# Twenty of the feed-forward down groups by seven products instead of eight, with their convolutions one pair later

## The edit

For the first ten of the twelve groups of each layer, a block of down weights (two outputs by two hidden tiles) is multiplied on two thirds of the tokens by seven products of sums (P1 to P7) and on the last third plainly (e1, e2): 33 matmuls for two outputs, where there were 36. Sums of the block's tiles (T1 to T4) are made on GpSimd by three operations, then split into high and low on ScalarE and GpSimd, as one more block ("T") in the same four slots. Sums of the hidden tiles are made on VectorE, and their lows on VectorE and GpSimd. What was added to x in one operation of 1056 columns per output is read from PSUM in 13 smaller ones (READS) per half group. The convolution, GELU and product of a pair move behind the next pair's start on VectorE, and the copies of the convolution's tails move from VectorE to ScalarE. The last two groups of a layer stay as they were.

```diff
+DOWN_STEPS = (("P1", 0), ("P5", 0), ("P2", 0), ("e2", 0), ("P6", 0), ("e1", 0), ("P1", 1), ("P3", 0), ("P5", 1),
+              ("P7", 0), ("P2", 1), ("P6", 1), ("e2", 1), ("P4", 0), ("P7", 1), ("P3", 1), ("e1", 1), ("P4", 1))
+READS = (("R1", 0), ("R2", 0), ("R6", 0), ("R1", 1), ("R3", 0), ("R4", 0), ("R2", 1), ("R6a", 1), ("R4", 1),
+         ("R3", 1), ("R5", 0), ("R6b", 1), ("R5", 1))
+DOWN = dict(P1=(("B11", "A11"),), P5=(("T1", "S1"),), P2=(("B21", "A12"),), P6=(("T2", "S2"),), P3=(("B22", "S4"),),
+            P7=(("T3", "S3"),), P4=(("T4", "A22"),), e2=(("B12", "E0"), ("B22", "E1")), e1=(("B11", "E0"), ("B21", "E1")))
...
         if half_down(f):
-            down((f - 2) // 2, half_outs(f))
+            g, i = group_of(f)
+            steps.extend((s, g, i + n) for s, n in DOWN_STEPS)
+            for n in range(2):
+                ops.extend((("d", g, i + n), ("T", g, i + n)))
...
-        end = ("d", op[1], 2 * op[2] + 1) if op[0] == "d" else (done_at(*op), op[1])
+        if op[0] == "T" or op[0] == "d" and op[1] < GROUPS - 2:
+            end = "P4" if op[0] == "T" else "P3", op[1], op[2]
+        else:
+            end = ("d", op[1], 2 * op[2] + 1) if op[0] == "d" else (done_at(*op), op[1])
...
+            def first_row(l, g, half):
+                cols = slice(half * T // 2, (half + 1) * T // 2)
+                pool.wait_ge(*FS[l].at("r_hi", 3 * g + 1))
+                pool.tensor_tensor(HLO[:, 0, cols], Z[2][:, cols], HHI[:, 0, cols].bitcast(F32), ALU.subtract
+                                   ).then_inc(FS[l]["r0_lo"], 1)
+            def down_sums(l, g, i):
+                w, n, op = raw(("d", g, i)), 12 * g + 3 * i, ("d", g, i)
+                wait_low(pool, l, op)
+                pool.tensor_tensor(w[:, 0:2, :], w[:, 1:3, :], w[:, 0:2, :], ALU.subtract).then_inc(FS[l]["t_sum"], 1)
+                pool.wait_ge(*FS[l].at("t_sum", n + 1))
+                pool.tensor_tensor(w[:, 2, :], w[:, 2, :], w[:, 0, :], ALU.subtract).then_inc(FS[l]["t_sum"], 1)
+                pool.wait_ge(*FS[l].at("t_sum", n + 2))
+                pool.tensor_tensor(w[:, 3, :], w[:, 3, :], w[:, 2, :], ALU.subtract).then_inc(FS[l]["t_sum"], 1)
...
                     if not on_dve(op):
                         low(l, op, op_hi(op), op_lo(op))
+                    if op[0] == "d" and op[1] < GROUPS - 2:
+                        down_sums(l, op[1], op[2])
+                    if op[0] in ("t2", "b12") and half_down(op[1]) and op[1] % 2 == 0:
+                        first_row(l, (op[1] - 2) // 2, int(op[0] == "b12"))
...
+                    for step, n in DOWN_STEPS:
+                        z, pair_op, sum_op = pair_banks(f, n), ("d", g, i + n), ("T", g, i + n)
...
+                        if step == "P1":
+                            ready(pair_op)
...
+                        if step == "P5":
+                            ready(sum_op)
...
+                        for j, (w, h) in enumerate(DOWN[step]):
+                            last = block(out, sum_op if w[0] == "T" else pair_op, B_AT[w], down_block(HHI, h),
+                                         down_block(HLO, h), j == 0 and step in ("P1", "P5", "P2", "e1", "e2"))
...
                     top(l, ("t4", f))
+                    if forms:
+                        third_row(g)
+                    if half_down(f):
+                        i = group_of(f)[1]
+                        top(l, ("d", g, i))
+                        top(l, ("T", g, i))
+                        top(l, ("d", g, i + 1))
+                        tap(f, 0)
+                        tap(f, 1)
+                        top(l, ("T", g, i + 1))
+                        for w in ("b11", "b21", "t1"):
+                            top(l, (w, f + 1))
...
+            def third_row(g):
+                act.wait_ge(*q.at("h_sum", 4 * g + 4))
+                act.activation(HHI[:, 2, :], Z[3][:, 0:T], ACT.Copy).then_inc(q["r_hi"], 1)
...
+                def h_sums(g):
+                    dve.wait_ge(*q.at("r_lo", 2 * g + 1))
+                    dve.wait_ge(*q.at("h_sum", 4 * g + 1))
+                    dve.tensor_tensor(third_of(Z[3], 1), third_of(Z[3], 1), third_of(Z[2], 1), SUB
+                                      ).then_inc(q["h_sum"], 1)
+                    dve.wait_ge(*q.at("h_sum", 4 * g + 2))
+                    dve.tensor_tensor(third_of(Z[3], 0), third_of(Z[3], 0), third_of(Z[3], 1), SUB
+                                      ).then_inc(q["h_sum"], 1)
+                    dve.tensor_tensor(third_of(Z[3], 2), third_of(Z[3], 1), third_of(Z[2], 0), ADD
+                                      ).then_inc(q["h_sum"], 1)
...
                 for f in range(1, FT):
-                    late = not half_down(f - 1)
-                    plain_third(f, 1)
+                    g = (f - 2) // 2
+                    forms = f % 2 == 0 and half_down(f)
+                    for v in (1, 0):
+                        conv_start(f - 1, v)
+                        conv_end(f - 1, v)
                     if f > 1:
                         third_sum(l, f)
+                    plain_third(f, 1)
+                    gated(f - 1)
+                    if f % 2 and f < FT - 3:
+                        third_difference((f - 1) // 2)
                     gate_first(f)
+                    if forms:
+                        second_low(g)
...
+                    if f > 1:
+                        fourth_sum(l, f)
                     value_first(f)
+                    if forms:
+                        h_sums(g)
...
                     value_second(f)
                     value_scaled(f)
+                    if forms:
+                        third_low(g)
...
                     gate_second(f)
+                    if half_down(f):
+                        for name, n in READS:
+                            read(f, name, n)
+                            if (name, n) == ("R6a", 1):
+                                weight_low(l, ("b11", f + 1))
+                        weight_low(l, ("b21", f + 1))
                         first_sums(l, f + 1)
```

More of the change, by code:

```diff
@@ L137, in half_down, with group_of @@
     return 2 <= f < FT - 2
-def half_outs(f):
-    return range(4 * (f % 2), 4 * (f % 2) + 4)
+def group_of(f):
+    return (f - 2) // 2, 2 * (f % 2)
+DOWN_STEPS = (("P1", 0), ("P5", 0), ("P2", 0), ("e2", 0), ("P6", 0), ("e1", 0), ("P1", 1), ("P3", 0), ("P5", 1),
+              ("P7", 0), ("P2", 1), ("P6", 1), ("e2", 1), ("P4", 0), ("P7", 1), ("P3", 1), ("e1", 1), ("P4", 1))
+READS = (("R1", 0), ("R2", 0), ("R6", 0), ("R1", 1), ("R3", 0), ("R4", 0), ("R2", 1), ("R6a", 1), ("R4", 1),
+         ("R3", 1), ("R5", 0), ("R6b", 1), ("R5", 1))
+B_AT = dict(B11=0, B12=1, B22=2, B21=3, T1=0, T3=1, T2=2, T4=3)
+H_AT = dict(A11=(0, 0), S3=(0, 1), E0=(0, 2), A12=(1, 0), A22=(1, 1), E1=(1, 2), S4=(2, 0), S2=(2, 1), S1=(2, 2))
+DOWN = dict(P1=(("B11", "A11"),), P5=(("T1", "S1"),), P2=(("B21", "A12"),), P6=(("T2", "S2"),), P3=(("B22", "S4"),),
+            P7=(("T3", "S3"),), P4=(("T4", "A22"),), e2=(("B12", "E0"), ("B22", "E1")), e1=(("B11", "E0"), ("B21", "E1")))
 def ffn_order():
     steps, ops, halves = [], [], []
[L148 to L152, removed]
     for f in range(FT):
@@ L158, in ffn_order @@
         if half_down(f):
-            down((f - 2) // 2, half_outs(f))
+            g, i = group_of(f)
+            steps.extend((s, g, i + n) for s, n in DOWN_STEPS)
+            for n in range(2):
+                ops.extend((("d", g, i + n), ("T", g, i + n)))
+                halves.append(("d", g, i + n))
     for g in (GROUPS - 2, GROUPS - 1):
-        down(g, range(KT))
+        steps.extend(("d", g, o) for o in range(KT))
+        for i in range(4):
+            ops.append(("d", g, i))
+            halves.append(("d", g, i))
     return {e: n for n, e in enumerate(steps)}, {e: n for n, e in enumerate(ops)}, halves
@@ L223, in half_over @@
     what, n = half[0], half[1]
+    if what == "d" and n < GROUPS - 2:
+        return [LOW["T", n, half[2]]]
     if what == "d" or n == 0:
         return [LOW[half]]
-    return {"b11": [LOW["t3", n]], "b21": [LOW["t4", n]], "b12": [LOW["b12", n], ("t3_sum", n)],
-            "b22": [LOW["b22", n], ("t3_sum", n)]}[what]
+    return {"b11": [LOW["t3", n]], "b21": [LOW["t4", n]], "b12": [LOW["b12", n], ("t34_sum", 2 * n - 1)],
+            "b22": [LOW["b22", n], ("t34_sum", 2 * n - 1)]}[what]
 def half_rank(half):
     what, n = half[0], half[1]
+    if what == "d" and n < GROUPS - 2:
+        return OP["T", n, half[2]]
     return OP[half if what == "d" or n == 0 else (dict(b11="t3", b21="t4", b12="b12", b22="t3")[what], n)]
@@ L262, in up_banks, with down_banks, pair_banks, reads_before @@
     return 3 if f % 2 else 0
[L265 to L272, removed]
+def down_banks(o):
+    return 3 * (o % 2)
+def pair_banks(f, n):
+    return up_banks(f) if n else 3 - up_banks(f)
+def reads_before(f):
+    return sum(len(READS) for e in range(f) if half_down(e))
+def read_at(f, name, n):
```

(120 more changed lines are left out.)

164 lines of the change are left out of this document (114 added, 50 removed).

## The computation

```python
D_MODEL, D_FF, FFN_CONV_W = 1024, 3072, 3
def conv_ffn(x, buf, w_up, conv_w, conv_b, w_down):
    u = x @ w_up                                         # 1024 -> 6144
    u_full = jnp.concatenate([buf, u], axis=1)
    uc = causal_dwconv(u_full, conv_w, conv_b)           # width 3, per channel
    new_buf = u_full[:, -(FFN_CONV_W - 1):]
    val, gate = uc[..., :D_FF], uc[..., D_FF:]
    return (jax.nn.gelu(gate) * val) @ w_down, new_buf   # 3072 -> 1024
```

## The kernel as it stood

| | before |
|---|---|
| median of 3 runs | 2516.29 us (2514.98 to 2516.74) |
| span of the profiled execution | 2515.4 us |
| TensorE busy | 2483.0 us (99%), 16340 matmuls |
| VectorE busy | 1724.6 us (69%) |
| ScalarE busy | 1060.5 us (42%) |
| GpSimd busy | 849.0 us (34%) |
| granted TensorE clock, tenths, in all 40 slices | 9 |

### Profiler output for the unedited kernel

The page is one execution under the profiler, slowest core; times in us unless marked ns, Lnnn a source line. Parts: engine busy times, 40 slices in busy tenths (PEclk is TensorE's granted clock), DMA queues, the critical chain, the costliest instruction groups (busy, mean ns, idle before and its releaser), DMA issues.

```text
span 2515.4 us, 41773 instructions
## 1 busy us (share of the span) xinstructions
PE 2483.0 (99%) x16340; PEld 2425.8 (96%) x16340; DVE 1724.6 (69%) x2796; ACT 1060.5 (42%) x1836; POOL 849.0 (34%) x527
## 2 busy tenths in 40 slices
PE   8999999999999999999999999999999999999998
PEld 7999999999999999998999999899999999999998
DVE  8877497666666666786655665649766666666678
ACT  5755253333333333334444444615433333333333
POOL 2001324334444333443333333023334344333341
PEclk9999999999999999999999999999999999999999
DMA  4112311111111111133233332411111111111112
GB/s 145 49 45 67 105 33 51 51 51 51 51 51 47 47 47 44 46 145 121 91 100 96 100 103 88 156 59 34 51 51 51 51 51 47 46 48 45 43 51 94
DMA packets 102770, 170.17 MB, mean 68 GB/s; under 512 B 11909, under 2 KB 50309, under 8 KB 102318
## 3 DMA queue, kind: packets, MB, share of 16 engines
q1 hardware_dynamic: 96622, 145.19, 17.9%
q10 hardware_dynamic: 5952, 22.30, 2.4%
HBM read 145.93 MB, written 26.23 MB: 68 GB/s over the span
## 4 chain that ended last, share of the span: by engine, by line
PE 78%; DVE 6%; ACT 1%; issue 1%; DVEq 0%; ACTq 0%
PE psum L1369 19%; PE psum L1225 12%; PE psum L1227 12%; PE psum L1226 12%; PE psum L1431 4%; PE psum L1435 3%; PE psum L1433 3%; PE psum L1465 2%; PE psum L1111 2%; PE psum L1489 2%; PE psum L1477 1%; PE psum L1668 1%; DVE line L2377 1%; DVE inverse_rms L2389 1%; DVE line L2337 0%
## 5 line engine op out<-in xcount | busy, mean ns | idle before, releaser
L742 POOL TENSOR_TENSOR w_lo<-w_raw,w_hi 128x512 fp32r<-128x512 f32 x232 | 371.3, 1602 | 780.9 <-ACT w_hi L1793 780.3
L1225 PE MATMUL psum<-xn_hi,w_hi 128*128 128x352 f32 x1568 | 506.0, 323 | 4.5 <-DVE w_lo L742 3.8
L1227 PE MATMUL psum<-xn_lo,w_hi 128*128 128x352 f32 x1568 | 505.8, 323 | 0.0
L1226 PE MATMUL psum<-xn_hi,w_lo 128*128 128x352 f32 x1568 | 504.6, 322 | 0.0
L1793 ACT ACTIVATE w_hi<-w_raw 128x512 fp32r<-128x512 f32 x294 | 184.1, 629 | 535.6 <-DVE w_raw L2623 317.3
L1369 PE MATMUL psum<-h_hi,w_hi 128*128 128x352 f32 x1032 | 332.4, 322 | 1.0 <-DVE x L2714 0.9
L1369 PE MATMUL psum<-h_hi,w_lo 128*128 128x352 f32 x1032 | 333.1, 323 | 0.0
L1369 PE MATMUL psum<-h_lo,w_hi 128*128 128x352 f32 x1032 | 332.4, 322 | 0.0
L1225 PEld LDWEIGHTS psum<-xn_hi,w_hi 128*128 128x128 f32 x1568 | 294.4, 188 | 6.7 <-DVE w_lo L742 2.8
L1227 PEld LDWEIGHTS psum<-xn_lo,w_hi 128*128 128x128 f32 x1568 | 295.9, 189 | 0.0
L1226 PEld LDWEIGHTS psum<-xn_hi,w_lo 128*128 128x128 f32 x1568 | 294.8, 188 | 0.0
(11 more groups left out here) (362 smaller groups left out, 5533.7 us busy)
## 6 DMA issues: line engine op xcount, KB each, us to landing
w_raw<-in_w SPq DMA_DIRECT2D x190, 256.0 KB, 2.8
w_raw<-in_w SPq DMA_DIRECT2D x56, 512.0 KB, 3.6
w_raw_third<-in_w SPq DMA_DIRECT2D x98, 256.0 KB, 2.9
k_pages<-in_cache_k SPq DMA_DIRECT2D x128, 64.0 KB, 2.0
v_pages<-in_cache_v SPq DMA_DIRECT2D x128, 64.0 KB, 2.0
scratch_line<-scratch_row ACTq DMA_DIRECT2D x1, 4608.0 KB, 20.8
x<-in_x SPq DMA_DIRECT2D x8, 528.0 KB, 8.5
scratch_x<-x ACTq DMA_DIRECT2D x1, 4224.0 KB, 13.5
```

Source lines behind the costliest of these rows:

```text
L742: return eng.tensor_tensor(out_lo, op_src(op), out_hi.bitcast(F32), ALU.subtract).then_inc(FS[l][LOW[op][0]], 1)
L1225: pe.matmul(out, op_hi(op)[:, k, :], hi, start=start, stop=False, skip_group_check=True)
L1226: pe.matmul(out, op_lo(op)[:, k, :], hi, start=False, stop=False, skip_group_check=True)
L1227: return pe.matmul(out, op_hi(op)[:, k, :], lo, start=False, stop=True, skip_group_check=True)
```

## Forecast, written ahead of the run

The prediction took TensorE to bound the FFN, with an urgent chain, mainly on GpSimd, making it wait in the down halves. 2516 us less 38 for saved matmuls plus 84 for waits gave 2562 us, range 2485 to 2640.

## On the chip

Change in run time: +12.3%.

The changed kernel takes 2825.2 us (2822.9 to 2826.9, 4 runs) against 2516.5 us (2515.0 to 2518.1): a ratio of 1.1226, 95% interval 1.121 to 1.1242. It is 309 us slower. One of the four runs of the kernel with the sums on VectorE, further down, fell in a slower state (2860.2 us) and is left out of its 2783.4 us.

A forecast was written before the change was run, and what follows sets the result against it.

The forecast's parts named there:

- The saving: FFN matmuls on TensorE: 33 instead of 36 per two outputs, 240 fewer, a gain of 38.5 us if nothing waits.
- The chain in front of the down half: GpSimd's lows and sums, ScalarE's highs, p7's end to second block's P5: 10.6 to about 12.4 us against 10.6.
- the prediction's own quick terms: Down-half chain at its quick end: 0.8 + 1.3 + 1.5 + 0.8 + 1.3 + 1.3 + 1.5 + 0.8 + 1.3 = 10.6 us.
- a discount for overstating: Down-half waits: 120 us lowered to about 84, because taking every lag whole was held to overstate.
- The convolutions at the next pair's start: VectorE, even pairs: hidden sums about 1.5 us after p7, chain about 2 us later, so 20 waits of 4 us.
- Durations taken from the quiet trace: Operation times from the earlier profile: GpSimd's low 1.28 us undisturbed, 2.04 beside VectorE; ScalarE's high 0.63.
- The clock: TensorE: no term for a lower clock; matmuls counted at one every 0.160 us.
- "Down-weight sums on GpSimd": Down half: two times three sums in GpSimd's urgent chain, 1.5 us a set at the quick end, 1.8 otherwise.

## Afterwards

### Why the prediction was wrong: direction right, two terms missing and the chain's first block overlooked

The change replaces 36 matmuls per two outputs by 33, and pays with sums of weights on GpSimd, sums of hidden rows and more reads on VectorE, and convolutions that run at the next pair's start. The forecast was slower, 2562 us with a range of 2485 to 2640; measured were 2825.2 us against 2516.5 us. The direction held, the size did not.

The main cause, outright: TensorE, which hardly waited in this part, now stands 220 us more, for two chains on the other engines that became urgent at once. 120 us are waits in the 40 down halves, nearly all for the low parts of the T blocks (the sums of down weights); 101 us are waits in the up products, for what the convolutions' new place makes late (74.7 us for ScalarE's copies, 26.3 for GpSimd's lows). Most waits of 2.2 us and more have a few us at half the clock at or behind them, and the matmuls take 125 us more than their count: some 90 at the half clock, the rest in stopping and starting again. Against that stand 38.5 us of saved matmuls: 220 + 125 - 38.5 = 306 us, the difference of the two profiled spans.

- **The saving** was right: 16,340 matmuls became 16,100, at 0.160 us each 38.5 us.
- **The chain in front of the down half** was named rightly in its parts: low of the down block, three sums, high and low of the T block, all between the end of p7, the up product whose slot the block takes, and the T block's first use. The step that failed is which T block binds. The prediction followed the chain to the second, with 66 matmuls (10.6 us) to hide behind; the first, with 39 (6.2 us), binds in all 40 halves, with 110.9 us of waits before it and 7.0 before the second. By the prediction's own quick terms, 0.8 + 1.3 + 1.5 + 0.8 + 1.3 = 5.7 us, the first T block came half a us early. In the odd half that was looked at it was ready 9.1 us behind p7 (670.06 to 679.20), and TensorE stood 2.73 us: the first down block's low began 3.2 us behind p7 instead of 0.8, because the high and the low of t4, the last weight sum of the up products, stood ahead of it and had waited for VectorE, and it took 1.95 us instead of 1.3. The waits were priced at 2 us a half in odd pairs and 4 in even ones, 120 us, and cut to 84 by a discount for overstating; measured are 2.7 and 3.3, 120.3 us. The discount was an error, and that the sum without it fits is luck, since it was worked out for the other block. Without the sums the kernel took 2663.5 us, and the waits in the down halves fell from 120.3 to 17.1 us.
- **The convolutions at the next pair's start** were seen only as a delay of the hidden sums. The step that failed is that they delay nothing else. ScalarE's copies of the up products' partial sums land in the very lines the convolution reads, and stand behind GELU and the hidden row's high part in ScalarE's list, so TensorE waited 74.7 us for PSUM banks, a wait that the prediction lacked, and 26.3 us before up products for GpSimd's lows. With the convolutions cut to 8 columns the kernel took 2656.6 us and these waits 13.2 us and nothing; with the gate's convolution alone put back into its own pair, nothing left out, 2778.5 us, 15.6 us and 0.2 us, partly given back in 28.5 us of waits for the reads of x and 12 us more of waits in the down halves.
- **Durations taken from the quiet trace** failed for VectorE. The prediction priced GpSimd's slowing beside VectorE (1.28 against 2.04 us) and not the reverse. A convolution operation that took 1.33 us takes 1.85 and 2.27 us now, where it meets GpSimd's lows of the next pair's first sums, and four of them take 8.2 us instead of 5.3. With those lows cut to 2 columns they took 1.63 and 1.58 us and the kernel 2749.3 us, part of which is GpSimd's own shorter list.
- **The clock** was left at its full level. It falls to 1.2 GHz at or behind most of the longer waits (granted clock 0.57 from 680 to 684 us, 0.50 from 708 to 714 us), and this makes some 90 of the 125 us. With both the sums and the convolutions out, the waits and the low clock go together: 2547.7 us, a granted clock of 0.99, and 27 us of slow matmuls. The clock follows the waits here; the two large causes take 278 of the 309 us, and 53 us of loss end with either of them.
- **"Down-weight sums on GpSimd"** is not by itself the fault: with the same sums on VectorE, 1.0 us a set instead of 1.65, the kernel still took 2783.4 us. It is their place in a chain with no slack that costs.

What stays open: some 70 us over the count of matmuls (2547.7 against 2478 us) are left with both causes out, 45 us of them waits of the same two kinds; what makes those was not tried. Nor was the lateness of t4's sum, ahead of the first down block, tried by itself.

### What to carry to other kernels

Where TensorE is busy for all of a stretch, price a trade of matmuls for work on other engines by the latest chain and not by idle shares: list every operation between the last free slot or buffer and the first use, for the first block as well as the last, in the order of each engine's list, and see whether an operation moved later now writes or frees something that TensorE waits for. Add to the waits the half clock behind them and the starting again, which here made 220 us of waits into 345. And take an operation's duration from a stretch in which its new neighbours run.

### What the runs showed of the hardware

- VectorE's operations with two SBUF operands and GpSimd's alternate: between 656 and 665 us each that began beside the other ended 1.12 to 1.19 us behind the other's end, so 1.33 us becomes 2.24 to 2.37, and GpSimd's 1.29 becomes 2.33 to 2.41. A read of two PSUM banks into x was not slowed: 0.89 us at 683.03, beside GpSimd's low at 683.13 (1.29 us), the mean of all of its size.
- TensorE's granted clock fell to 0.50 at or behind idle times of about 3 us (2.73 and 3.16 us) and the matmul spacing rose from 0.160 to 0.293 us; at the first of them the fall came about 1 us after the matmuls had started again, at the second the matmuls began at the low clock. Not every such wait had it (49 of the 60 over 2.2 us from 390 us on), and shorter ones could: with sums and convolutions both out it fell behind waits of 1.24 and 0.50 us at 526 to 529 us.
- GpSimd's subtraction took 0.46, 0.74 and 1.29 us for 128, 256 and 512 float32 columns; VectorE's 0.29, 0.43 and 0.68 us. ScalarE followed GpSimd's last sum by about 0.1 us (677.13 to 677.23).
